# The last head's denominators are asked for later, behind more held output-projection work, and the last transposes come one group earlier

### Which function is being tuned?

```python
hcat = x @ w_in[l]
...
# LongNet mixture; the patterns are merged by their softmax denominators
o_dil = dilated_mixture_attn(heads(q_d), heads(k_d), heads(v_d), rel_bias)   # 8 heads
...
mix = jnp.concatenate([o_dil, o_sg, o_mem], axis=-1) @ w_out[l]   # 2048 -> 2048
x = layer_norm(DEEPNORM_ALPHA * x + mix, ln1_g[l], ln1_b[l])
f = (jax.nn.silu(x @ w_gate[l]) * (x @ w_up[l])) @ w_down[l]      # 5632 inner
x = layer_norm(DEEPNORM_ALPHA * x + f, ln2_g[l], ln2_b[l])
```

### What does the change do?

In the first part, a second tile's groups 1 and 2 are also held at 15 products: TensorE does the three held groups of tile 0, then group (1, tile 1), then the denominators, then group (2, tile 1), and only then waits for the normalized head. Before, the denominators stood behind two held groups with one held group after them. The number of products is the same, and so is the order of all groups from (3, tile 1) on. In the second part, the transposes of tile 7 move from behind the third "up" group to between the third "gate" and "up" groups, and ScalarE casts tile 7 ahead of the third silu.

```diff
                             held[c] = begin(("wo", 0, c))
                             for j in range(15):
                                 wo_mm(c, 0, held[c], j)
-                            if c == 2:
+                        held1 = {}
+                        for c in (1, 2):
+                            held1[c] = begin(("wo", 1, c))
+                            for j in range(15):
+                                wo_mm(c, 1, held1[c], j)
+                            if c == 1:
                                 denominators(7)
                         wait_normed(e, 8)
                         wo_c0(0)
                         wo_mm(1, 0, held[1], 15)
+                    elif t == 1:
+                        wo_c0(1)
+                        wo_mm(1, 1, held1[1], 15)
                     else:
...
                         if t == 0:
                             wo_mm(c, 0, held[c], 15)
+                        elif (c, t) == (2, 1):
+                            wo_mm(2, 1, held1[2], 15)
...
-                    if n == 1:
-                        transposes(6)
+                    if n in (1, 2):
+                        transposes(n + 5)
                     group(("up", f, tb), lambda k: w[:, k, 128:256], lambda k: x1T[:, k, tb * 512:(tb + 1) * 512])
-                    if n == 2:
-                        transposes(7)
...
                     if n == 1:
                         transposed(6)
+                        ln1_copies(7)
                     if n == 2:
-                        ln1_copies(7)
                         transposed(7)
```

### What did one profiled run look like?

The page is one execution under the profiler, slowest core; times in us unless marked ns, Lnnn a source line. Parts: engine busy times, 40 slices in busy tenths (PEclk is TensorE's granted clock), DMA queues, the critical chain, the costliest instruction groups (busy, mean ns, idle before and its releaser), DMA issues.

```text
span 1569.1 us, 25707 instructions; the slowest of 8 cores (1559.6 to 1569.1 us)
## 1 busy us (share of the span) xinstructions
PE 1528.9 (97%) x9390; PEld 876.6 (56%) x9390; DVE 884.0 (56%) x1504; ACT 313.8 (20%) x552; POOL 118.4 (8%) x156
## 2 busy tenths in 40 slices
PE   6999999999999989999999999999999999999997
PEld 2474554455555545444444444444444488888886
DVE  1673100068888877886776677667766511111177
ACT  2210010144444432233111221122112100000000
POOL 4100000000001010000000000000000100000000
PEclk9999999999999999999999999999999999999998
DMA  9999775729999392743656455445554698674433
GB/s 136 164 174 178 143 131 82 134 53 136 137 140 142 73 284 80 203 157 89 108 96 103 81 89 97 84 81 88 97 85 81 97 178 161 128 147 78 121 130 121
DMA packets 151845, 191.78 MB, mean 122 GB/s; under 512 B 54402, under 2 KB 98178, under 8 KB 150315
## 3 DMA queue, kind: packets, MB, share of 16 engines
q0 software_dynamic: 67456, 125.58, 49.9%
q1 hardware_dynamic: 81180, 59.84, 14.0%
q10 hardware_dynamic: 3087, 4.72, 1.8%
HBM read 281.30 MB, written 39.10 MB: 204 GB/s over the span
## 4 chain that ended last, share of the span: by engine, by line
PE 87%; DVE 5%; DMA 4%; issue 3%; ACT 1%; DVEq 0%; POOL 0%; ACTq 0%; SPq 0%; POOLq 0%
PE psf L733 32%; PE psf L771 20%; PE psf L438 14%; PE psf L515 12%; PE psf L427 2%; DMA T<-tz 2%; PE psf L665 1%; PE psf L529 1%; PE psf L418 1%; DMA xTo<-xTo 1%; PE psf L413 1%; DMA ln1b<-ln1b 1%; DVE xr L1321 1%; DMA gu<-wgu 1%; DVE xr L1305 1%
## 5 line engine op out<-in xcount | busy, mean ns | idle before, releaser
L733 PE MATMUL psf<-xs,gu 128*128 128x512 bf16 x656 | 148.3, 379 | 0.0
L733 PE MATMUL psf<-x1T,ws 128*128 128x512 bf16 x656 | 148.3, 379 | 0.0
L733 PE MATMUL psf<-x1T,gu 128*128 128x512 bf16 x656 | 148.3, 379 | 0.0
L515 PE MATMUL psf<-xTh,wv 128*128 128x512 bf16 x512 | 126.1, 379 | 0.0
L515 PE MATMUL psf<-xTo,wv 128*128 128x512 bf16 x512 | 125.5, 379 | 0.0
L1443 DVE SCALAR_TENSOR_TENSOR Y<-Y,psf 128x256 f32<-128x256 f32 x48 | 20.2, 420 | 183.9 <-PE psf L771 165.7
L771 PE MATMUL psf<-wdB,hTa 128*128 128x256 bf16 x1024 | 117.0, 273 | 0.0
L438 PE MATMUL psf<-wv,xTh 128*128 128x512 bf16 x512 | 111.0, 379 | 0.0
L733 PEld LDWEIGHTS psf<-x1T,ws 128*128 128x128 bf16 x656 | 64.2, 98 | 77.4
L733 PEld LDWEIGHTS psf<-xs,gu 128*128 128x128 bf16 x656 | 64.2, 98 | 77.4
L733 PEld LDWEIGHTS psf<-x1T,gu 128*128 128x128 bf16 x656 | 64.2, 98 | 77.4
(11 more groups left out here) (205 smaller groups left out, 2206.5 us busy)
## 6 DMA issues: line engine op xcount, KB each, us to landing
gu<-wgu POOLq DMA_DIRECT2D x44, 1024.0 KB, 8.7
wdB<-wd POOLq DMA_DIRECT2D x12, 704.0 KB, 17.8
wdA<-wd POOLq DMA_DIRECT2D x12, 704.0 KB, 22.8
xTh<-xTh POOLq DMA_DIRECT2D x8, 1024.0 KB, 43.1
wv<-winqk POOLq DMA_DIRECT2D x8, 1024.0 KB, 11.3
wob<-wout POOLq DMA_DIRECT2D x4, 2048.0 KB, 23.2
woc<-wob POOLq DMA_DIRECT2D x8, 1024.0 KB, 12.4
xr<-xo SPq DMA_DIRECT2D x8, 768.0 KB, 4.3
```

Of the source, the lines that this page charges most:

```text
L515: ins = e.matmul(ps[:, :], lhsT=sl[:, k, c0:c0 + 128], rhs=rhs, start=(k == 0), stop=(k == 15))
L733: ins = e.matmul(ps[:, :], lhsT=w(k), rhs=x(k), start=start and k == 0, stop=stop and k == 7, skip_group_check=not start)
```

### How fast was the old version?

| what | value |
|---|---|
| median of 3 runs | 1571.5 us (1570.44 to 1573.15) |
| profiled execution, its own time | 1570.65 us |
| its span on the slowest core (core 5) | 1569.1 us |
| spans of the 8 cores | 1559.6 to 1569.1 us |
| TensorE (PE) busy | 1528.9 us, 97% |
| VectorE (DVE) busy | 884.0 us, 56% |
| ScalarE (ACT) busy | 313.8 us, 20% |

### Faster or slower?

Slower: a run takes 0.51% more time than it did.

The changed kernel is slower: the ratio of its runs to those of the kernel before is 1.0051, with a 95% interval of 1.004 to 1.0061. On 1571.5 us that is +8.0 us (6.3 to 9.6), to 1579.5 us. (The plain median over its 11 runs, 1580.94 us, holds four runs in which one die ran at a lower clock; the ratio leaves them out.) The profiled execution took 1575.94 us, its span on core 5, again the slowest, 1574.4 us against 1569.1.

A forecast was written before the change was run, and what follows sets the result against it. The start of VectorE's normalizing chain was taken to set the stage's end: 1571.5 + 6.5 (later start) + 1.5 (moved transposes) = 1579.5 us, less a little if ln1b lands sooner; predicted 1579.3 us, range 1575.5 to 1582.0.

The forecast's parts named there:

- TensorE is 97% busy, but VectorE sets this stage's pace: Output projection from the first normalized tile: VectorE takes 12.2 us per tile, TensorE would need about 11.5.
- without a wait: VectorE's normalizing, once started on tile 0, was said to go on tile by tile every 12.2 us, never waiting.
- +6.5 us for the 30 products: Ahead of the denominators: 30 more products make the normalized head, ln1b's load and VectorE's chain about 6.5 us later.
- What carries those 6.5 us: Before tile 0's normalizing: the delay runs through denominators, normalized head and ln1b's load, whose landing starts VectorE; 6.5 us.
- TensorE gives its lead back in waits: Output projection: TensorE, ahead at first, waits for evictions of held groups, then for the first tiles' cast and copies.
- the wait forecast for the first cast: At the first tiles' transposes: TensorE was to wait for the cast after its eviction waits; no size of its own.
- +1.5 us for the moved transposes: Tile 7's transposes: some 4.4 us wait for the cast, 1.82 us copy wait hidden; balance about +1.5 us.
- a wait that was already covered: Before the last head's products: the wait for the normalized head was almost covered, so next to nothing is won.

### Why was the prediction right, and where it was not?

**The outcome and its cause.** Forecast was 1579.3 us, measured 1571.5 x 1.0051 = 1579.5 us. The main cause: 30 products of a second tile were put ahead of the last products of the first tile (its close), and VectorE, which sets the pace of this stage at 12.19 us per tile, can't begin before that close. With these held groups alone VectorE's start (its first normalizing instruction on tile 0) moved from 20.87 to 27.34 us behind the first held product on a core where nothing else was waited for, and the kernel took 8.5 us more (6.6 to 10.5). That such a start costs its full delay was shown without any held group: in the kernel before with nothing but the loads of ln1g and ln1b later, the start moved by 9.8 us and the time by 10.5 (7.7 to 13.5). On all 48 cores of six traces the last transposes came 94.50 to 94.58 us behind VectorE's start. That forecast and measurement agree to 0.2 us is in part luck: alone, the two parts of the change cost 8.5 and 3.0 us, together 8.0. Averaged over the cores the parts cost 7.0 and 3.1 us, the whole 8.6 (1571.9 against 1563.3 us).

**TensorE is 97% busy, but VectorE sets this stage's pace.** Right. TensorE's own work per tile is about 11.5 us, VectorE's period 12.19, in both traces. Moving TensorE's work to an earlier place can't shorten such a stage, and putting it ahead of what VectorE waits for lengthens it. The Trainium skill, in Perfetto Trace Analysis under Optimization Strategy, says that a kernel can have several regimes with a different most-contended engine in each, and has one look for the gaps in the regime of interest. The trace agrees as to the gaps, but the busy shares would mislead: in the 73.5 us between VectorE's first normalizing instructions on tiles 0 and 6 (core 5 before) TensorE was busy 97%, VectorE 91%, yet VectorE waited for no other engine, and TensorE did, for ScalarE's copies. The prediction's "without a wait" holds up to there. Ahead of tile 7 VectorE stands 4.1 us until ScalarE has the first silu, in every kernel alike; whether that wait could be won was not tried.

**+6.5 us for the 30 products.** Right in size: VectorE's start, counted from the first held product (the first of the groups begun without the last head), went by the median over the cores from 21.4 to 27.8 us, and +6.47 us where nothing else interfered. On core 5 it was only 5.09 us, since ln1b then landed 10.8 us after its issue instead of 12.2.

**What carries those 6.5 us.** Here a step failed. The prediction took the landing of ln1b, the layer norm's shift vector, for what starts VectorE, and so saw the delay run through the denominators, the normalized head and that load. With the denominators put back behind two of the same five held groups (and tile 7's transposes where they were), the load was asked for as early as before and VectorE never waited for it, yet it started at 27.3 us, and the kernel was still 5.2 us slower (3.1 to 7.2). The link is the close of tile 0 on TensorE, and the evictions behind it. The wait for ln1b that the slowest core showed (2.50 us) was real but only laid on top: cores 1, 3, 4 and 6 of the same execution didn't have it, and started VectorE at 20.7 to 20.9 us. In the changed kernel cores 0, 2, 4 and 6 didn't have it, and started at 27.1 to 27.3 us all the same. The same 30 products lie on both routes, so the sum came out right by the wrong route, which is luck.

**TensorE gives its lead back in waits.** Right in the main, and the first waits are those named: 1.75, 0.36 and 1.07 us for evictions of held groups, then 1.63 us for a copy; the wait forecast for the first cast didn't come on core 5. The eviction waits aren't the cost, though. In the kernel before with only the loads of ln1g and ln1b later there is none of them, and TensorE waits 5.60 us for the first cast instead.

**+1.5 us for the moved transposes.** The mechanism was right, the size too small. TensorE waited 4.42 us (forecast 4.4) for the cast instead of 0.97, and the wait of 1.82 us for the copy was gone: +1.63 us. But from the transposes of tile 7 to the gate/up loop it took 27.0 us instead of 24.9, +2.1 us by the medians, and alone the move cost 3.0 us (1.1 to 4.9). What was left out is TensorE's clock, which the longer wait brought down. Busy time by stretch on core 5 after the change (the PEclk column is the granted clock as a share of 2.4 GHz):

```profile
core 5: us, PE busy (x) PEld busy (x) DVE busy (x) ACT busy (x) POOL busy (x), PEclk, DMA share, GB/s
...
721.10:728.00 6.90, 6.90 (x36) 3.05 (x32) 2.94 (x5) 6.50 (x8) 0.00 (x0) 1.00 0.00 2
728.00:734.20 6.20, 1.77 (x17) 1.63 (x17) 5.99 (x6) 2.69 (x5) 0.00 (x0) 0.77 0.32 127
734.20:745.00 10.80, 10.80 (x44) 4.58 (x43) 0.72 (x2) 2.03 (x3) 0.00 (x0) 0.82 0.07 26
```

The 3 us from the end of the wait on, by themselves:

```profile
732.60:735.60 3.00, 3.00 (x20) 2.18 (x21) 1.63 (x1) 2.14 (x3) 0.00 (x0) 0.50 0.81 321
```

And before:

```profile
717.90:724.80 6.90, 6.90 (x36) 3.13 (x34) 2.98 (x5) 5.88 (x7) 0.00 (x0) 1.00 0.05 18
724.80:732.20 7.40, 4.64 (x33) 2.35 (x31) 6.58 (x7) 4.69 (x6) 0.00 (x0) 0.96 0.36 142
732.20:743.00 10.80, 10.76 (x44) 4.67 (x45) 1.83 (x2) 0.60 (x1) 0.74 (x1) 0.87 0.02 2
```

Before, the clock fell on this core too, though less; on four of the eight cores (0, 1, 3, 6) it stayed at full. With the transposes moved, in both kernels that move them, it was low on all eight in the 3 us after the wait, at 0.50 to 0.61. The Trainium skill, in TensorE: Matmul & The Clock Gate under What's actually happening, has a gate that passes either half or all of the array's 2.4 GHz clock, by how busy the array has been. The trace agrees: 0.50, which is 1.2 GHz, is its lower level, granted here after 4.4 us in which TensorE stood still.

### What carries over to other kernels?

Ask of a stage which engine's first instruction starts its chain and at which pace it then goes; here work moved ahead of that first instruction cost its whole length, however free it looked on the engine that does it, and a wait that was already covered gave nothing back. Where two waits end close together (here the load of ln1b and the close of tile 0), look at all cores: a core without the one shows the other. And before an instruction is moved ahead in program order, check that its input is ready there. Otherwise the engine, which keeps to program order, only waits sooner (here 4.42 us instead of 0.97), with the work it could have done in the meantime behind the wait.

### What was not expected of the hardware?

- A constant load can take quite different times: the 1 MB broadcast of ln1b landed 12.2 us after its issue on core 5 before, 10.8 us after the change, and 15.6 us in the kernel that asked for it 5.4 us later, each time between the load of ln1g and one of xr. Why it was slowest there was not tried.
- Shorter waits, too, can lower TensorE's clock, on some cores and not on others: in the kernel before, with 0.97 us in front of the last transposes and 1.82 to 2.29 us behind them on every core, four cores kept the full clock and took 23.6 to 24.5 us to the gate/up loop, and four lost it in part and took 25.3 to 26.5 us.
